# A two-block transformer kernel on one core: the context work is spread over six experts instead of five, and the gate chain of every expert is cut into two column parts

## The chip, the cores and the metric

The kernel is one launch on one core of a Trainium2 chip. The metric is the time of an execution on the device in microseconds (us), as the median of several runs. TensorE (PE in the profile) multiplies matrices, VectorE (DVE) and ScalarE (ACT) do the elementwise work, GpSimd (POOL) prepares small selection tables, and SyncE (SP) issues nearly every load of weights.

## The reference, cut to what matters

Two blocks of a model run one behind the other on 256 tokens of width 1024, in float32. The first ends in a layer of 16 experts. Each expert takes its 32 best tokens and computes a gated MLP with a hidden width of 2816:

```python
def run_expert(args):
    wg, wu, wd, ie, ge = args
    xe = h[b_rows, ie]
    he = jax.nn.silu(xe @ wg) * (xe @ wu)
    return (he @ wd) * ge[..., None].astype(h.dtype)
```

The second block has a latent path and a context path. The context path does not need the first block: it projects 256 context tokens down (`w_dq`, `w_dkv`), normalises them by their root mean square, projects them up (`w_uq`, `w_ukv`), attends over itself with 8 heads, goes through `w_o`, a gate and a LayerNorm, and then through an MLP of hidden width 4096 (`mlp_w1`, `mlp_w2`).

```python
q = _rms_norm(h @ w_dq, q_norm) @ w_uq
kv = _rms_norm(c_kv, kv_norm) @ w_ukv
out_c = _block_attention(qc[:, :, :, None], kc, vc, scale) @ w_o
```

## The kernel before, in words

All weights come through one ring of 8 slots of 1536 KB in the on-chip memory. SyncE issues the loads in the order in which `plan` was called. The load of piece n waits until TensorE has released piece n - 8 (`released`), and TensorE waits until a piece has landed (`arrived`). Because the order is fixed, a piece whose slot is held holds up every load behind it.

An expert has 24 pieces. Pieces 0 to 15 are rows of `w_gate` and `w_up` in turn (128 x 2816 floats, 1408 KB each), pieces 16 to 22 are three chunks of `w_down` each (1536 KB) and piece 23 is the last chunk (512 KB). That is 33,792 KB, or 34.6 MB, for an expert. `expert_pe` multiplies pieces 0 to 15 (the gate phase), then waits for the gate chain: ScalarE takes exp(-gate), VectorE adds 1, takes the reciprocal and multiplies twice (`expert_act`, `expert_dve`), TensorE transposes the result in six parts and ScalarE and VectorE copy these out. Then come the eight pieces of `w_down` (the down phase), with the gathering of the next expert's tokens behind piece 17, then the scatter product with `gs`, and VectorE adds that to `x` before the next gate phase may write the same banks.

The context path is done beside the experts. After each gate or up piece i of expert e, TensorE calls `context(e, i)`, which runs a part of the context work. ScalarE and VectorE take their shares of it in program order between two experts' chains, so what stands there must be over before the next chain starts. `CTX_AFTER` says behind which piece the context weights are loaded. Before the change the parts are: transposes and down projections in expert 0, with the norm and its transposes at its end; both up projections in expert 1; all eight attention units in expert 2; `w_o` and the LayerNorm in expert 3; the second gate and modulation in expert 4. `LEAD` is the number of such experts that are written out straight (5). The next 8 experts run in a loop of pairs, with 4 pieces of the context MLP of 1024 KB each inside each expert; then one expert stands straight and the last two run in a loop of their own.

The weights of context parts are 2048 KB (`dq`), 1280 KB (`dkv`), 3072 KB (`uq`), 2048 KB (`ukv`) and 4096 KB (`o`).

Of the kernel before, what the change touches and what calls it, by code (L numbers as in the profile page):

```python
# [120 lines left out]
def build(nc, A):  # L121
    ctx = ExitStack()
    with nc.Block(no_gpsimd_drain=True) as block, ctx:
# [264 lines left out]
        class Attention:  # L388
# [68 lines left out]
            def act(self, act):  # L457
                for u, unit in enumerate(self.units):
# [10 lines left out]
                    last.then_inc(exp_done.sem, 1)  # L469

            def dve(self, dve, own, tally):
                def top(u):
# [24 lines left out]
                for u, unit in enumerate(self.units):  # L497
# [19 lines left out]
                    if u >= 1:  # L517
                        results(u - 1)
                results(len(self.units) - 1)
# [709 lines left out]
        def mlp_piece(layer, w, g):  # L1229

            if w == 1:
# [32 lines left out]
        finals = Loop([lambda m, i=i: moe_piece(m + FINAL, i) for i in range(PIECES)], N_EXPERTS - FINAL)  # L1264
# [233 lines left out]
        class LatentAttention:  # L1498
# [110 lines left out]
            def act_down(self, act):  # L1609

                cq, ckv = self.buf["cq"], self.buf["ckv"]
                self.run_t.ev(act, "act")
                self.run_d.ev(act, "act")
                self.run_d.finished(act)
                rms_act(act, self.a, self.v, [cq[:, 0, :], cq[:, 1, :], ckv[:, 0, 0:KV_RANK], ckv[:, 1, 0:KV_RANK]],
                        view(self.buf["cqT"], 1, 1024)[:, 0, :], 0)
                self.run_c.ev(act, "act")
# [6 lines left out]
            def dve_down(self, dve):  # L1624
                cq, ckv, kpe, v = self.buf["cq"], self.buf["ckv"], self.buf["kpe"], self.v
                self.run_t.ev(dve, "dve")
                self.run_d.ev(dve, "dve")
                self.run_d.finished(dve)
# [14 lines left out]
                self.run_c.ev(dve, "dve")  # L1643
# [22 lines left out]
            def pe_q(self, pe):  # L1666
                self.run_c.finished(pe)
                self.run_uq.pe(pe)

            def pe_kv(self, pe):  # L1670
                self.run_uq.finished(pe)
                self.run_ukv.pe(pe)
# [43 lines left out]
        moe_used = sem("moe_piece_used")  # L1716
        xe_ready, gs_ready = sem("xe_ready"), sem("gs_ready")
        own_ready, weighed_ready, gathered_out = \
            sem("own_ready"), sem("weighed_ready"), sem("moe_gathered")
        e_exp, e_h, e_tr, e_trA, e_trV = (sem(f"moe_{n}") for n in ("exp", "h", "tr", "trA", "trV"))  # L1720
# [3 lines left out]
        def expert_pe(pe, e, piece, used, between):  # L1724
# [18 lines left out]
            pe.wait_ge(e_h, e + 1)  # L1743
            for i in range(6):
                at = ps[:, 3, P * i:P * i + P] if i < 4 else ps[:, 0, P * (i - 4):P * (i - 4) + P]
                src = hg[:, i:512:4] if i < 4 else hg[:, 508 + i:768:2]
                last = nc.tensor.transpose(at, src, ident)  # L1747
            last.then_inc(e_tr, 1)
            pe.wait_ge(e_trA, e + 1)
            pe.wait_ge(e_trV, e + 1)  # L1750
            for i in range(2 * KC, PIECES):
                w = piece(i)
                c0 = 3 * (i - 2 * KC)
                for half in range(2):
                    for c in range(c0, min(c0 + 3, FCH)):
# [5 lines left out]
                        last = nc.tensor.matmul(ps[32 * j:32 * j + 32, 1 + half, :], hgT[:, at:at + 32],  # L1761
# [23 lines left out]
        def expert_act(act, e):  # L1785
            act.wait_ge(moe_used, e * PIECES + 2 * KC)
            nc.scalar.activation(eg[:, 0:512], ps[:, 0, :], ACT.Exp, scale=-1.0)
            nc.scalar.activation(eg[:, 512:768], ps[:, 2, 0:256], ACT.Exp, scale=-1.0).then_inc(e_exp, 1)
            act.wait_ge(e_tr, e + 1)
            nc.scalar.activation(hgT[:, 0:512], ps[:, 3, :], ACT.Identity).then_inc(e_trA, 1)  # L1790
            act.wait_ge(moe_used, e * PIECES + PIECES)
            nc.scalar.activation(ye[:, 0:512], ps[:, 1, :], ACT.Identity).then_inc(e_yA, 1)

        def expert_dve(dve, e):
            dve.wait_ge(e_exp, e + 1)
# [3 lines left out]
            dve.wait_ge(e_own, e * 4 + 2)  # L1799
# [19 lines left out]
        def _(pe):  # L1819
# [7 lines left out]
            def context(e, i):  # L1827
# [17 lines left out]
                elif e == 2 and i % 2 == 1:  # L1845
                    next(units)
                    if i == 15:
                        next(units, None)
# [70 lines left out]
            with pe.Fori(0, N_EXPERTS - FINAL) as m:  # L1919
                def piece(i):  # L1920
                    return slot(finals.arrived(pe, m, i), SLOT)
# [613 lines left out]
```

## Time and profile before

| what | value |
|---|---|
| time, median of 3 runs | 2593.07 us (2590.96 to 2593.77) |
| profiled execution | 2594.86 us, span 2593.1 us |
| TensorE busy | 2194.9 us, 85% of the span |
| VectorE busy | 529.0 us, 20% |
| ScalarE busy | 237.3 us, 9% |
| bytes moved | 786.11 MB, mean 303 GB/s |

The span is the time from the first to the last record of the profile, and the execution's own time is 1.8 us longer. The first expert begins at about 225 us and the last one ends at about 1681 us. Busy shares are means over stages that have different limits, so the stages are looked at one by one below.

### The profile page before, as it was taken

Reading aid. Unit: us, or ns where it says so; the run is one execution under the profiler, and the core shown is the slowest. Engines: PE = TensorE matmul, PEld = TensorE weight load, DVE = VectorE, ACT = ScalarE, POOL = GpSimd, SP = SyncE. Lnnn points to the kernel's source line nnn. Section 1 sums busy time; section 2 is a strip of 40 time slices with the busy share of each in tenths; the row PEclk is TensorE's granted clock in tenths of the full one; section 3 lists DMA queues with packets and bytes.
Section 4 is the critical chain, followed back from the end, with each engine's and each line's share of the span. In section 5 each row is a group of like instructions: output and inputs, shape, how many; then the busy total and the mean of one; then the engine's idle time right before and its main releaser. Section 6 shows DMA issues by size and latency. Waiting matters only on the chain.

```text
span 2593.1 us, 27853 instructions
## 1 busy us (share of the span) xinstructions
PE 2194.9 (85%) x11996; PEld 1173.0 (45%) x11996; DVE 529.0 (20%) x986; ACT 237.3 (9%) x536; POOL 37.9 (1%) x109
## 2 busy tenths in 40 slices
PE   7987789778778878987988566599899999989998
PEld 6444354323334334433433122255466665445665
DVE  1332222331110111011011301124310030163002
ACT  1221111100000000000000000012110000061000
POOL 0000000000000000000000000000020000000000
PEclk9997899889889889888989998899999999999999
DMA  8866999999999999999999999964194431124440
GB/s 312 339 245 250 391 383 424 376 413 381 420 412 414 416 420 420 407 421 420 400 420 420 425 424 425 418 257 183 71 291 160 146 122 65 73 74 146 156 152 33
DMA packets 146560, 786.11 MB, mean 303 GB/s; under 512 B 11187, under 2 KB 66202, under 8 KB 93522
## 3 DMA queue, kind: packets, MB, share of 16 engines
q1 hardware_dynamic: 140104, 774.50, 74.4%
q10 hardware_dynamic: 6346, 9.95, 1.2%
q8 instruction: 92, 1.51, 0.2%
q14 instruction: 18, 0.15, 0.0%
HBM read 783.34 MB, written 6.12 MB: 304 GB/s over the span
## 4 chain that ended last, share of the span: by engine, by line
PE 72%; DMA 14%; DVE 9%; issue 3%; ACT 2%; SPq 1%; ACTq 0%; DVEq 0%
PE ps L285 14%; PE ps L2154 9%; PE ps L2161 8%; PE ps L1761 8%; DMA ring<-in_w_up 8%; PE ps L1733 6%; DMA ring<-in_mlp_w 5%; PE ps L318 4%; PE ps L1910 4%; PE ps L1738 3%; DVE expert_work L1798 3%; PE ps L1902 2%; PE ps L1769 2%; PE ps L415 2%; PE ps L1781 2%
## 5 line engine op out<-in xcount | busy, mean ns | idle before, releaser
L1733 PE MATMUL ps<-ring,xe 128*32 128x512 f32 x2048 | 304.4, 660 | 116.2 <-DMA ring<-in_w_up 43.1
L1761 PE MATMUL ps<-ring,expert_work 128*32 128x512 f32 x1408 | 212.1, 708 | 11.0 <-ACT expert_work L1790 11.0
L1738 PE MATMUL ps<-ring,xe 128*32 128x256 f32 x2048 | 206.4, 469 | 0.0
L1733 PEld LDWEIGHTS ps<-ring,xe 128*32 128x32 f32 x2048 | 63.2, 116 | 226.5 <-issue 91.8
L1738 PEld LDWEIGHTS ps<-ring,xe 128*32 128x32 f32 x2048 | 76.8, 114 | 173.7 <-issue 173.7
L1747 PE MATMUL ps<-cst,expert_work 128*128 128x128 f32 x96 | 24.9, 431 | 148.2 <-DVE expert_work L1804 148.2
L1761 PEld LDWEIGHTS ps<-ring,expert_work 128*32 128x32 f32 x1408 | 57.1, 124 | 145.6 <-issue 128.0
L1910 PE MATMUL ps<-ring,c_qT 128*128 128x512 f32 x256 | 114.1, 598 | 6.9 <-DMA ring<-in_mlp_w 6.9
L1902 PE MATMUL ps<-hT,ring 128*128 128x256 f32 x512 | 114.8, 382 | 4.3 <-DMA ring<-in_mlp_w 4.3
L2154 PE MATMUL ps<-mlp_x_hT,ring 128*128 128x256 f32 x512 | 114.2, 383 | 1.9 <-DVE mlp_x_hT L366 1.9
L2154 PE MATMUL ps<-mlp_n_hT,ring 128*128 128x256 f32 x512 | 112.6, 379 | 1.8 <-DVE mlp_n_hT L366 1.8
L2161 PE MATMUL ps<-ring,mlp_n_h 128*128 128x512 f32 x256 | 111.8, 592 | 0.0
L2161 PE MATMUL ps<-ring,mlp_x_h 128*128 128x512 f32 x256 | 111.8, 592 | 0.0
L1902 PEld LDWEIGHTS ps<-hT,ring 128*128 128x128 f32 x512 | 96.0, 190 | 26.2 <-DMA ring<-in_mlp_w 7.5
L2154 PEld LDWEIGHTS ps<-mlp_x_hT,ring 128*128 128x128 f32 x512 | 98.4, 192 | 20.5 <-issue 7.3
L2154 PEld LDWEIGHTS ps<-mlp_n_hT,ring 128*128 128x128 f32 x512 | 97.2, 190 | 19.9 <-issue 7.3
L1747 PEld LDWEIGHTS ps<-cst,expert_work 128*128 128x128 f32 x96 | 18.5, 221 | 157.5 <-DVE expert_work L1804 157.5
L285 PE MATMUL ps<-na_hT,ring 128*128 128x256 f32 (+1 forms) x256 | 82.8, 486 | 1.5 <-ACT na_hT L354 1.5
L1798 DVE RECIPROCAL expert_work<-expert_work 128x768 f32<-128x768 f32 x16 | 79.2, 4953 | 0.6
L1910 PEld LDWEIGHTS ps<-ring,c_qT 128*128 128x128 f32 x256 | 47.3, 190 | 70.1 <-issue 70.1
L2008 DVE TENSOR_TENSOR c_qT<-c_qT 128x512 f32<-128x512 f32 x16 | 11.1, 693 | 316.0 <-ACT c_qT L1976 316.0
L2161 PEld LDWEIGHTS ps<-ring,mlp_n_h 128*128 128x128 f32 x256 | 48.6, 190 | 56.1 <-issue 55.5
(399 smaller groups left out, 2139.7 us busy)
## 6 DMA issues: line engine op xcount, KB each, us to landing
ring<-in_w_gate SPq DMA_DIRECT2D x128, 1408.0 KB, 16.2
ring<-in_w_up SPq DMA_DIRECT2D x128, 1408.0 KB, 16.1
ring<-in_w_down SPq DMA_DIRECT2D x112, 1536.0 KB, 23.2
ring<-in_mlp_w SPq DMA_DIRECT2D x96, 1024.0 KB, 8.8
ring<-in_ada_w SPq DMA_DIRECT2D x32, 1536.0 KB, 12.4
ring<-in_w_in SPq DMA_DIRECT2D x8, 1536.0 KB, 18.6
ring<-in_na_w_qkv SPq DMA_DIRECT2D x12, 1024.0 KB, 8.6
ring<-in_w_down SPq DMA_DIRECT2D x16, 512.0 KB, 23.4
```

Source lines behind the costliest of these rows:

```text
L285: last = nc.tensor.matmul(bank[0:rows, lo:hi], lhsT, rhs, start=start, stop=stop)
L318: last = nc.tensor.matmul(self.part(i), lhsT, rhs, start=(k == 0 and i % self.per == 0), stop=(k == depth - 1), skip_group_check=True)
L415: last = nc.tensor.matmul(ps[:, self.bank + u % 2, lo:hi], lhsT, rhs, start=start, stop=stop, skip_group_check=True)
L1733: nc.tensor.matmul(ps[32 * j:32 * j + 32, up, :], xe[:, k, :], w[:, :, 4 * j:4 * j + 4], start=(k == 0), stop=(k == KC - 1))
L1738: last = nc.tensor.matmul(ps[32 * j:32 * j + 32, 2, 256 * up:256 * up + 256], xe[:, k, :], two, start=(k == 0 and not up), stop=(k == KC - ...
L1761: last = nc.tensor.matmul(ps[32 * j:32 * j + 32, 1 + half, :], hgT[:, at:at + 32], w[:, (c - c0) * D + 512 * half:(c - c0) * D + 512 * hal ...
L1769: nc.tensor.matmul(ps[:, 3, lo:hi], lhsT, rhs, start=start, stop=stop)
L1798: nc.vector.reciprocal(eg[:, 0:768], eg[:, 0:768]).then_inc(e_own, 1)
L1902: last = nc.tensor.matmul(ps[:, 3, S * fc:S * fc + S], w1[:, k, fc * P:(fc + 1) * P], buf["hT"][:, k, :], start=(k == 0), stop=(k == KC - 1))
L1910: last = nc.tensor.matmul(ps[:, CB[2 * t + half], :], m_h1[:, g, S * fc + t * P:S * fc + (t + 1) * P], w2[:, fc, 512 * half:512 * half + 512],
L2154: last = nc.tensor.matmul(ps[:, g % 2, S * fc:S * fc + S], w1[:, k, fc * P:(fc + 1) * P], hT[:, k, :], start=(k == 0), stop=(k == KC - 1))
L2161: last = nc.tensor.matmul(ps[:, 4 + 2 * t + half, :], h1[:, g, fc, t * P:(t + 1) * P], w2[:, fc, 512 * half:512 * half + 512], start=False ...
```

## The change

- `LEAD` is 6. The parts of the context work stand behind other pieces: `dkv` at (0, 12) instead of (0, 11), the norm's transposes at (1, 1) instead of (0, 15), the up projections of q in two parts at (1, 4) and (1, 7), those of k and v in two parts at (1, 12) and (1, 15), the attention units at five places in expert 2 and three in expert 3, `w_o` in expert 4, the second gate in expert 5.
- The norms stand behind the gate chains. `expert_act` and `expert_dve` take a function `beside`, which is run after the chain and the gathering, and ahead of the copy of the expert's output to `ye`. The root mean square norm runs there in expert 0 and the LayerNorm in expert 4.
- The gate chain is in two column parts, 512 and 256 columns wide, each with its own count of `e_exp` and `e_h`. TensorE transposes the first four parts and starts on `w_down`; the last two are transposed ahead of piece 19, and their copy (`e_trV`) is waited for ahead of piece 21.
- The halves of the down product change banks (1 and 0 instead of 1 and 2).
- The last two experts are written out straight.

```diff
-        LEAD, PAIRS = 5, GROUPS // 4
-        CTX_AFTER = {(0, 8): ("dq",), (0, 11): ("dkv",), (1, 2): ("uq",), (1, 8): ("ukv",),
-                     (3, 6): ("o0",), (3, 9): ("o1",), (3, 12): ("o2",)}
+        LEAD, PAIRS = 6, GROUPS // 4
+        CTX_AFTER = {(0, 8): ("dq",), (0, 12): ("dkv",), (1, 4): ("uq",), (1, 12): ("ukv",),
+                     (4, 2): ("o0",), (4, 6): ("o1",), (4, 10): ("o2",)}
...
+        UNITS = [(2, i) for i in (3, 6, 9, 12, 15)] + [(3, i) for i in (2, 5, 8)]
...
-            pe.wait_ge(e_h, e + 1)
-            for i in range(6):
-                at = ps[:, 3, P * i:P * i + P] if i < 4 else ps[:, 0, P * (i - 4):P * (i - 4) + P]
-                src = hg[:, i:512:4] if i < 4 else hg[:, 508 + i:768:2]
-                last = nc.tensor.transpose(at, src, ident)
+            pe.wait_ge(e_h, e * 2 + 1)
+            for i in range(4):
+                last = nc.tensor.transpose(ps[:, 3, P * i:P * i + P], hg[:, i:512:4], ident)
             last.then_inc(e_tr, 1)
             pe.wait_ge(e_trA, e + 1)
-            pe.wait_ge(e_trV, e + 1)
             for i in range(2 * KC, PIECES):
                 w = piece(i)
+                if i == 2 * KC + 3:
+                    pe.wait_ge(e_h, e * 2 + 2)
+                    for n in range(2):
+                        last = nc.tensor.transpose(ps[:, 2, P * n:P * n + P], hg[:, 512 + n:768:2], ident)
+                    last.then_inc(e_tr2, 1)
+                elif i == 2 * KC + 5:
+                    pe.wait_ge(e_trV, e + 1)
...
-            nc.vector.tensor_scalar(eg[:, 0:768], eg[:, 0:768], 1.0, None, ALU.add).then_inc(e_own, 1)
-            dve.wait_ge(e_own, e * 4 + 1)
-            nc.vector.reciprocal(eg[:, 0:768], eg[:, 0:768]).then_inc(e_own, 1)
...
+            for n, (lo, hi, gate, up) in enumerate(((0, 512, ps[:, 0, :], ps[:, 1, :]),
+                                                    (512, 768, ps[:, 2, 0:256], ps[:, 2, 256:512]))):
+                part = eg[:, lo:hi]
+                dve.wait_ge(e_exp, e * 2 + (n + 1))
+                nc.vector.tensor_scalar(part, part, 1.0, None, ALU.add).then_inc(e_own, 1)
+                dve.wait_ge(e_own, e * 6 + (3 * n + 1))
+                nc.vector.reciprocal(part, part).then_inc(e_own, 1)
+                dve.wait_ge(e_own, e * 6 + (3 * n + 2))
+                nc.vector.tensor_tensor(part, gate, part, ALU.mult).then_inc(e_own, 1)
+                dve.wait_ge(e_own, e * 6 + (3 * n + 3))
+                nc.vector.tensor_tensor(part, up, part, ALU.mult).then_inc(e_h, 1)
+            dve.wait_ge(e_tr2, e + 1)
+            nc.vector.tensor_copy(hgT[:, 512:768], ps[:, 2, 0:256]).then_inc(e_trV, 1)
             dve.wait_ge(gathered_out, e + 2)
...
+            if beside:
+                beside(dve)
             dve.wait_ge(moe_used, e * PIECES + PIECES)
...
-            lat.dve_down(dve)
-            expert_dve(dve, 0)
-            lat.dve_up(dve)
+            lat.dve_first(dve)
+            expert_dve(dve, 0, lat.dve_norm)
+            lat.run_c.ev(dve, "dve")
+            lat.run_uq.ev(dve, "dve")
+            lat.run_ukv.ev(dve, "dve")
             expert_dve(dve, 1)
```

On VectorE this stood in expert 3 between the last two evacuations of `w_o` and the copy of the transposed part (cx is the context stream, c_cq the loaded gain and shift, expert_work the gate buffer):

```order
L1483 SCALAR_TENSOR_TENSOR cx<-cx,ps 128x512
L801 BN_STATS stats_c<-cx 128x6 x2
L802 BN_AGGR stats_c<-stats_c 128x2
...
L812 TENSOR_TENSOR cx<-cx,c_cq 128x1024
L1796 TENSOR_SCALAR expert_work<-expert_work 128x768
L1798 RECIPROCAL expert_work<-expert_work 128x768
L1800 TENSOR_TENSOR expert_work<-ps,expert_work 128x512
L1801 TENSOR_TENSOR expert_work<-ps,expert_work 128x256
L1803 TENSOR_TENSOR expert_work<-ps,expert_work 128x512
L1804 TENSOR_TENSOR expert_work<-ps,expert_work 128x256
L1806 COPY expert_work<-ps 128x256
```

Now the same engine has this in expert 4, from the second part of the gate chain to the copy of the expert's output:

```order
L1829 TENSOR_SCALAR expert_work<-expert_work 128x256
L1831 RECIPROCAL expert_work<-expert_work 128x256
L1833 TENSOR_TENSOR expert_work<-ps,expert_work 128x256
L1835 TENSOR_TENSOR expert_work<-ps,expert_work 128x256
L1837 COPY expert_work<-ps 128x256
L1348 TENSOR_TENSOR xe<-ps,vcol 128x256
L1840 COPY gs<-ps 128x256
L811 BN_STATS stats_c<-cx 128x6 x2
...
L822 TENSOR_TENSOR cx<-cx,c_cq 128x1024
L1844 COPY expert_work<-ps 128x512
L1847 TENSOR_TENSOR x<-ps,x 128x1024 x2
```

The LayerNorm has moved from ahead of a gate chain to between the gathering and the output copy of the next expert.

On TensorE the end of expert 0's gate phase and its down phase read like this before (ring is the weight slots, c_cq and c_qpe hold the normalised context projections):

```order
L1738 MATMUL ps<-ring,xe 32x256 x4
L283 MATMUL ps<-cst,c_cq 128x128 x8
L283 MATMUL ps<-cst,c_qpe 128x128 x6
L1747 MATMUL ps<-cst,expert_work 128x128 x6
L1761 MATMUL ps<-ring,expert_work 32x512 x12
L1769 MATMUL ps<-chosen,h 128x32 x16
L1771 MATMUL ps<-cst,weighed 128x128 x2
L1761 MATMUL ps<-ring,expert_work 32x512 x32
L1781 MATMUL ps<-expert_work,gs 128x512 x4
```

The same place of TensorE now:

```order
L1762 MATMUL ps<-ring,xe 32x256 x4
L1769 MATMUL ps<-cst,expert_work 128x128 x4
L1789 MATMUL ps<-ring,expert_work 32x512 x12
L1797 MATMUL ps<-chosen,h 128x32 x16
L1799 MATMUL ps<-cst,weighed 128x128 x2
L1789 MATMUL ps<-ring,expert_work 32x512 x6
L1777 MATMUL ps<-cst,expert_work 128x128 x2
L1789 MATMUL ps<-ring,expert_work 32x512 x26
L1809 MATMUL ps<-expert_work,gs 128x512 x4
```

The 14 transposes of the norm's result are gone from the end of the gate phase (they stand behind the second piece of expert 1), and two of the six chain transposes stand inside the down phase.

## Rows read from the trace of the kernel before

**Rows 1.** Page, busy share of the DMA engines in 40 slices of the span.

```profile
DMA  8866999999999999999999999964194431124440
```

**Rows 2.** Windows cut at the reciprocals of experts 0 to 5, 12 to 14: engines, clock, DMA, GB/s.

```profile
core 0: us, PE busy (x) PEld busy (x) DVE busy (x) ACT busy (x) POOL busy (x), PEclk, DMA share, GB/s
281.90:377.70 95.80, 83.06 (x528) 44.43 (x528) 18.00 (x25) 7.70 (x17) 1.29 (x5) 0.93 0.91 374
377.70:472.00 94.30, 81.02 (x552) 38.72 (x552) 27.56 (x53) 10.23 (x36) 1.29 (x5) 0.91 1.01 424
472.00:573.20 101.20, 79.61 (x488) 34.27 (x488) 29.34 (x39) 6.97 (x12) 1.29 (x5) 0.90 0.95 392
573.20:652.80 79.60, 56.94 (x432) 23.12 (x432) 14.52 (x19) 4.71 (x9) 1.29 (x5) 0.90 0.93 382
...
748.60:1403.90 655.30, 547.68 (x3416) 262.17 (x3416) 92.19 (x99) 22.83 (x42) 9.05 (x35) 0.91 1.01 415
...
1484.50:1566.10 81.60, 49.84 (x392) 17.35 (x392) 11.75 (x12) 2.07 (x4) 1.29 (x5) 0.92 1.01 425
```

**Rows 3.** Windows around the stretches with less traffic, same columns.

```profile
290.00:310.00 20.00, 18.39 (x127) 7.95 (x126) 1.87 (x4) 1.19 (x2) 1.29 (x5) 0.84 0.81 316
...
335.00:345.00 10.00, 10.00 (x72) 6.61 (x74) 0.85 (x2) 0.77 (x2) 0.00 (x0) 1.00 0.40 143
...
480.00:500.00 20.00, 18.39 (x130) 8.32 (x129) 1.87 (x4) 1.19 (x2) 1.29 (x5) 0.90 0.73 283
...
580.00:605.00 25.00, 21.75 (x136) 9.85 (x136) 3.42 (x7) 1.19 (x2) 1.29 (x5) 0.87 0.76 287
```

**Rows 4.** Timeline of expert 1's chain and down phase: start, duration, engine, line, what.

```profile
376.23 0.60 ACT L1787 ACTIVATE expert_work<-ps 128x512 f32<-128x512 f32 x1 [3.06 <-PE ps L1738]
...
377.14 0.56 DVE L1796 TENSOR_SCALAR expert_work<-expert_work 128x768 f32<-128x768 f32 x1 [3.70 <-ACT expert_work L1788]
377.74 4.95 DVE L1798 RECIPROCAL expert_work<-expert_work 128x768 f32<-128x768 f32 x1
...
383.33 0.41 DVE L1801 TENSOR_TENSOR expert_work<-ps,expert_work 128x256 f32<-128x256 f32 x1
...
384.86 1.55 PE L1747 MATMUL ps<-cst,expert_work 128*128 128x128 f32 x6 [8.69 <-DVE expert_work L1804]
...
387.10 5.99 PE L1761 MATMUL ps<-ring,expert_work 128*32 128x512 f32 x24 [0.69 <-ACT expert_work L1790]
...
404.16 0.69 DVE L1811 COPY expert_work<-ps 128x512 f32<-128x512 f32 x1 [6.33 <-PE ps L1761]
...
411.18 1.12 PE L1733 MATMUL ps<-ring,xe 128*32 128x512 f32 x8 [2.50 <-issue]
```

**Rows 5.** Timeline of TensorE: two gate pieces, two attention units, one part of w_o.

```profile
342.50 1.14 PE L1733 MATMUL ps<-ring,xe 128*32 128x512 f32 x8
...
344.01 1.15 PE L1733 MATMUL ps<-ring,xe 128*32 128x512 f32 x8
...
424.42 0.70 PE L415 MATMUL ps<-kTc,c_qT 128*128 128x256 f32 x2
...
431.55 0.70 PE L415 MATMUL ps<-kTc,c_qT 128*128 128x256 f32 x2
...
521.63 10.57 PE L318 MATMUL ps<-ring,c_qT 128*128 128x512 f32 x24
```

**Rows 6.** Timeline of SyncE's issues of loads at the up projection of q.

```profile
320.23 0.33 SPq L243 DMA_DIRECT2D ring<-in_w_gate  x1
341.09 0.80 SPq L243 DMA_DIRECT2D ring<-in_mla_w_ukv  x2
```

**Rows 7.** Window over the context LayerNorm on VectorE.

```profile
561.99:572.74 10.75, 1.73 (x20) 0.38 (x12) 10.06 (x15) 2.36 (x4) 0.00 (x0) 0.69 1.01 423
```

**Rows 8.** Windows over the last expert's chain and down phase, and in expert 5.

```profile
1645.90:1673.90 28.00, 18.55 (x128) 8.48 (x128) 8.74 (x9) 1.47 (x3) 0.00 (x0) 0.76 1.01 412
770.00:775.00 5.00, 5.00 (x32) 1.25 (x25) 0.16 (x1) 0.00 (x0) 0.83 (x3) 0.58 0.90 339
```

More of the change, by code:

```diff
@@ L457, in act, with act_units @@
             def act(self, act):
+                for _ in self.act_units(act):
+                    pass
+            def act_units(self, act):
                 for u, unit in enumerate(self.units):
@@ L469, in act, with dve_units @@
                     last.then_inc(exp_done.sem, 1)
+                    yield u
             def dve(self, dve, own, tally):
+                for _ in self.dve_units(dve, own, tally):
+                    pass
+            def dve_units(self, dve, own, tally):
                 def top(u):
@@ L1263, in build @@
         FINAL = AFTER_PAIRS + 1
-        finals = Loop([lambda m, i=i: moe_piece(m + FINAL, i) for i in range(PIECES)], N_EXPERTS - FINAL)
+        plan_expert(FINAL)
         ids_x = {}
@@ L1918, in _ @@
             straight(AFTER_PAIRS)
-            with pe.Fori(0, N_EXPERTS - FINAL) as m:
-                def piece(i):
-                    return slot(finals.arrived(pe, m, i), SLOT)
-                def used(i):
-                    finals.uses(i, moe_used, FINAL * PIECES + i + 1, PIECES)
-                expert_pe(pe, m + FINAL, piece, used, lambda i: None)
-            finals.end()
+            straight(FINAL)
         @block.sync
@@ L1954, in _ @@
             nc.scalar.activation(small[:, 63:64], zeros[:, 0:1], ACT.Identity).then_inc(e_sc, 1)
-            lat.act_down(act)
-            expert_act(act, 0)
-            lat.act_up(act)
-            expert_act(act, 1)
-            lat.att.act(act)
-            expert_act(act, 2)
+            lat.act_first(act)
+            expert_act(act, 0, lat.act_norm)
+            lat.run_c.ev(act, "act")
+            lat.run_uq.ev(act, "act")
+            lat.run_ukv.ev(act, "act")
+            expert_act(act, 1)
+            lat.run_q.ev(act, "act")
+            units = lat.att.act_units(act)
+            for at in UNITS:
+                if at == (3, 2):
+                    expert_act(act, 2)
+                next(units)
+            next(units, None)
             lat.att.finished(act)
@@ L1986, in _ @@
             nc.vector.memset(small[:, 62:63], 0.0).then_inc(xe_ready, 1)
-            lat.dve_down(dve)
-            expert_dve(dve, 0)
-            lat.dve_up(dve)
-            expert_dve(dve, 1)
-            lat.att.dve(dve, dve_own, dve_count)
-            expert_dve(dve, 2)
+            lat.dve_first(dve)
[3 more added lines that the diff above has]
+            lat.run_ukv.ev(dve, "dve")
+            expert_dve(dve, 1)
+            lat.run_q.ev(dve, "dve")
+            units = lat.att.dve_units(dve, dve_own, dve_count)
+            for at in UNITS:
+                if at == (3, 2):
+                    expert_dve(dve, 2)
+                next(units)
+            next(units, None)
             run_g1.ev(dve, "dve")
```

103 lines of the change are left out of this document (54 added, 49 removed).

## The prediction

> **What bounds the kernel now.** I read the page's slices first, then windows of one expert each, then shorter windows where the traffic sinks, and last the timeline of the engines inside them. In the slices the reader should see that the DMA engines are busy at nine tenths for some 22 slices in a row [rows 1]. That stretch is the experts, 225 to 1681 us. There the weights' transfer sets the pace: an expert alone in straight code takes 81.6 us at 425 GB/s while TensorE is busy 49.8 us of it [rows 2]. 34.6 MB at 424 to 425 GB/s are 81.5 us, so this expert is nothing but its transfer. For such a stretch, work that TensorE saves is worth nothing by itself. What counts is how long the transfers stand still, and they stand still only when all 8 slots are full and TensorE is behind.
>
> They do in the first experts. I compare each window with what its weights need at 424 GB/s. Expert 1 (with uq and ukv, 39.8 MB, 94 us) took 95.8 us, expert 2 (81.5 us) took 94.3, expert 3 (with w_o, 38.8 MB, 91.5 us) took 101.2, and expert 4 (81.5 us) took 79.6 because it found a full ring [rows 2]. TensorE explains these: a gate piece costs it 1.51 us [rows 5], 16 of them 24.2, and from the end of the gate phase to the next one's first product pass 34.95 us (376.23 to 411.18) [rows 4]. So an expert alone needs 59.1 us of TensorE's line, waits for its chain included. A unit of attention costs (431.55 - 424.42) - 2 x 1.51 = 4.1 us [rows 5]; eight of them make expert 2 some 93 us against 81.5 of transfer.
>
> The stretches in which traffic sinks are four [rows 3]. Their loss against 424 GB/s: 20 x (424 - 316)/424 = 5.1 us at 290, 10 x 281/424 = 6.6 us at 335, 20 x 141/424 = 6.7 us at 480, and 25 x 137/424 = 8.1 us at 580. The sum is 26.5 us. The first, third and fourth come just after a gate chain, when TensorE has released nothing for over ten microseconds. The second comes where the slots of uq are held: SyncE waits from 320.23 to 341.09, 20.9 us, for their release [rows 6].
>
> **The change part by part.** All the bytes stay the same and in nearly the same order. So the end of the experts moves by the idle time of the transfers that is removed, and no more.
>
> *Gate chain.* It takes 10.9 us from 376.23 to 387.10 [rows 4]. With the first part alone on the way, VectorE starts about 0.3 us earlier (one Exp instead of two), the addition drops by a third of 0.56 (0.2), the reciprocal by a third of 4.95 (1.65), the two narrow products go (0.45 each with their gaps, 0.9), and four transposes replace six (a third of 1.55, 0.5). That is 3.5 us per expert, and leaves 7.4. The second part costs VectorE about 0.2 + 1.65 + 0.9 = 2.75 us beside the first down pieces (5.99 us for two [rows 4], then the gathering), so it is ready before piece 19. Its cover is those 6 us; without it TensorE would wait 3 us. Sixteen times 3.5 would be 56 us, but behind full queues it is worth nothing where the transfer sets the pace.
>
> *Spreading.* TensorE's need per expert after the change, from 59.1 - 3.5 = 55.6 us: expert 1 keeps both up projections, 95.8 - 3.5 plus about 1 for the norm's transposes (the 1.1 of qpe go) = 93 against 94 of transfer; expert 2 has five units, 55.6 + 20.5 + 2 = 78 against 81.5; expert 3 three units and the gate with its transposes, 55.6 + 12.3 + 5 = 73 against 81.5; expert 4 has w_o in parts of 24, 24 and 16 records, 55.6 + 10.57 x 64/24 = 84 [rows 5]; expert 5 about 65 against 81.5. None is above its transfer any more. So I count the dips at 290, 480 and 580 as gone: 5.1 + 6.7 + 8.1 = 19.9 us.
>
> *Held slots.* uq's slots are now held from (1, 4) to the end of (1, 7): the same 20.9 us and three gate pieces between, 4.5 us more. Before them TensorE is a few microseconds less late. I keep this dip at 6.6 us. Its bounds are 0 (TensorE arrives early and the queue never runs out) and 6.6 + 4.5 = 11.1.
>
> *Norms.* The LayerNorm occupies VectorE for 10.75 us [rows 7]. It stood ahead of expert 3's chain, and now it stands ahead of the copy of expert 4's output, and TensorE's scatter and the next gate phase are queued behind that copy. VectorE idles 6.33 us ahead of that copy [rows 4], and now starts about 1.3 us later because the two transposes stand ahead of piece 19. That leaves 5 us, so the scatter is some 6 us late: 84 + 6 = 90 us against 91.5 of transfer. It costs nothing on the path, and up to 6 if expert 4 came in late. The root mean square norm in expert 0 is about 6 us of short steps against the same 5 us: at most 1, set at 0.
>
> *Pairs.* Seven windows in the loop take 655.3 us at 415 GB/s [rows 2]. If they ran at 419, as good ones do, 655.3 x 4/419 = 6.3 us would go. A part is a dip such as 339 GB/s at 770 us, where TensorE runs at 0.58 of its clock, near its 1.2 GHz level, well after the chain [rows 8]. A chain of 7.4 us leaves more room. I take half, 3.1; bounds 0 and 7.
>
> *Last expert.* Behind it the path is no longer the transfer. But its down pieces land at 412 GB/s over 28.0 us, from 1645.9 to 1673.9 [rows 8], which is 11.5 MB, exactly its w_down. TensorE, 3.5 us earlier, would wait for the last pieces. I take 1.5 us; bounds 0 and 3.5.
>
> *Restarts.* The losses in [rows 3] hold whatever it costs to fill the queue again. The Trainium skill (DMA: Bandwidth & Descriptors, Anatomy of one DMA) puts a fixed cost of about 2.0 us on each DMA, mostly its completion. By it three removed stops would give another 6 us or so, and the sum would be near 30. The windows already count the slow restart (143 GB/s over 10 us) [rows 3], so nothing is added here.
>
> **Sum.** 19.9 + 3.1 + 1.5 = 24.5 us. The profiled execution took 2594.9 us with its span of 2593.1 and would come to 2570.4. It lay 1.8 above the median of 2593.07, so the median should come to **2568.6**.
>
> **The rivals.**
> - *Less comes back (0.17).* Expert 1 stands at 93 against 94 us, so any microsecond more there keeps TensorE behind and a dip stays after its chain. With uq's hold at 11.1 instead of 6.6 and one dip of 5 to 7 us kept, the gain is 24.5 - 4.5 - 6 = 14: 2579. For it speaks that expert 1 still has the most context work; against it the 3.5 us of the chain.
> - *More comes back (0.20).* uq's dip goes too (6.6), and the pairs lose all 6.3 and the last expert gives 3.5: 19.9 + 6.6 + 6.3 + 3.5 = 36, so 2557. For it speaks that expert 0 leaves TensorE earlier by the norm; against it that the slots are held longer.
> - *The change doesn't do what it says (0.03).* TensorE would wait at piece 19 for the second part or at 21 for its copy, as VectorE is late. Then the chain is moved and not shortened, the dips at 290 and 580 stay (the latter for the LayerNorm), and what goes is the one at 480, 6.7 us, less 4.5 for the longer hold: 2 us, 2591.
> - *Slower (0.04).* The spread experts leave TensorE waiting between pieces; if its clock then fell to 1.2 GHz in the gate phases of experts 1 to 5, each microsecond of its work would cost another. It decides at 24.5 us of TensorE work at the lower level that is not so now; all of expert 1's 35 us of projections would give 2593 + 10 = 2604. Against it: the straight expert, where TensorE waits for nearly every piece, has a granted clock of 0.92 [rows 2]. The Trainium skill (TensorE: Matmul & The Clock Gate, HAM oscillation) tells of a kernel that restarted at the lower clock after each wait for its weights. Here the trace does not bear it out.
>
> **How the numbers follow.** My own case has 0.56 and a range of 2561 to 2576 (pairs 0 to 7, hold 0 to 11, last expert 0 to 3.5, not all at one end). The range for 8 in 10 takes in both neighbours: 2554 to 2583. A measurement of this kernel tells about 0.2%, 5 us, from no change. Faster by more than that: 0.56 + 0.17 + 0.20 = 0.93, less 0.01 of the low rival's tail, 0.92. The third rival is mostly within 0.2%: with that tail 0.04. Slower: 0.04.
>
> **What would show it.** From the end of a gate phase to the first down product 7.4 us in all 16 experts. No window of 20 us after a chain in experts 0 to 4 below 400 GB/s; one dip of some 10 us in expert 1. Reciprocals of experts 2 and 3 less than 94.3 and 101.2 us behind the one before, that of expert 4 more than 79.6. A wait of TensorE for the output copy of about 6 us more in expert 4, without a dip. The reciprocal of expert 15 at about 1624 instead of 1647.5. The forecast is wrong if TensorE in experts 2 and 3 does not come to wait for pieces, or if the loop of pairs gives back time.

## The result and the profile after

The changed kernel took 2581.85 us as the median of 14 executions (2571.45 to 2590.35), against 2593.18 us for the kernel before (14 executions, 2588.63 to 2598.20). The ratio is 0.9961, 95% interval 0.9952 to 0.9969. Forecast were 2568.6 us in 2554 to 2583, a gain of 24.5 us; measured is a gain of 11.3. The direction holds, and the time lies just inside the range for 8 in 10; it lies outside the range of the forecast's own case (2561 to 2576), and more than half of the gain is missing. The profiled execution after took 2582.17 us with a span of 2580.1, so 13.0 us less than the span before.

First the windows by expert, cut at the reciprocals of the first column part, the answer to [rows 2]:

```profile
core 0: us, PE busy (x) PEld busy (x) DVE busy (x) ACT busy (x) POOL busy (x), PEclk, DMA share, GB/s
277.80:389.20 111.40, 94.07 (x534) 46.76 (x534) 21.02 (x38) 13.78 (x30) 1.29 (x5) 0.88 0.87 361
389.20:470.20 81.00, 71.03 (x500) 31.97 (x500) 22.73 (x40) 7.93 (x26) 1.29 (x5) 0.96 1.00 422
470.20:549.00 78.80, 63.97 (x484) 29.31 (x484) 20.32 (x35) 7.15 (x21) 1.29 (x5) 0.96 1.01 424
549.00:642.20 93.20, 79.64 (x456) 30.80 (x456) 17.38 (x22) 2.06 (x4) 1.29 (x5) 0.95 1.01 423
642.20:726.00 83.80, 59.30 (x432) 23.70 (x432) 24.66 (x33) 7.47 (x12) 1.29 (x5) 0.94 1.01 424
821.70:1475.60 653.90, 551.24 (x3416) 256.04 (x3416) 94.40 (x112) 22.82 (x42) 9.04 (x35) 0.95 1.01 417
```

From the second row on every expert runs at the pace of its weights, 422 to 424 GB/s. The first row, from expert 0's reciprocal to expert 1's, holds everything that is still lost: 111.4 us instead of the 93 to 94 forecast, and instead of 95.8 before. The last row is the seven windows of the loop of pairs, 653.9 us against 655.3.

The stretches behind the chains of experts 0 to 4, the answer to the dips of [rows 3], same columns:

```profile
285.00:305.00 20.00, 20.00 (x120) 8.37 (x113) 3.56 (x14) 3.25 (x9) 1.29 (x5) 0.70 1.00 413
395.00:415.00 20.00, 18.71 (x125) 7.72 (x124) 3.44 (x7) 1.16 (x2) 1.29 (x5) 0.89 1.01 427
476.00:496.00 20.00, 19.20 (x125) 7.78 (x124) 3.02 (x7) 0.67 (x2) 1.29 (x5) 0.87 1.01 423
555.00:575.00 20.00, 19.31 (x124) 7.81 (x124) 2.75 (x6) 0.60 (x1) 1.29 (x5) 0.88 1.01 424
648.00:668.00 20.00, 19.31 (x125) 7.83 (x124) 8.99 (x17) 2.08 (x3) 1.29 (x5) 0.90 1.01 424
```

The three dips that the forecast counted as gone are gone. The next windows, same columns, show where traffic still sinks:

```profile
330.00:345.00 15.00, 15.00 (x91) 9.39 (x90) 1.54 (x3) 0.77 (x2) 0.00 (x0) 1.00 0.64 271
345.00:360.00 15.00, 12.41 (x92) 7.07 (x91) 0.85 (x2) 0.77 (x2) 0.00 (x0) 1.00 0.53 204
360.00:375.00 15.00, 10.55 (x44) 7.49 (x45) 1.27 (x3) 1.15 (x3) 0.00 (x0) 0.77 1.02 429
375.00:390.00 15.00, 12.83 (x70) 5.07 (x68) 3.09 (x5) 3.73 (x6) 0.00 (x0) 1.00 0.80 323
```

Against 424 GB/s these lose 15 x 153/424 = 5.4 us and 15 x 220/424 = 7.8 (13.2 from 330 to 360), and 15 x 101/424 = 3.6: 16.8 us, all in expert 1, where 6.6 were forecast. SyncE's issues and its waits, by what it waited for (total, times, longest), say why; they answer to [rows 6]:

```profile
325.36 0.33 SPq L243 DMA_DIRECT2D ring<-in_w_gate  x1
351.06 0.33 SPq L243 DMA_DIRECT2D ring<-in_w_up  x1
351.43 0.43 SPq L243 DMA_DIRECT2D ring<-in_w_gate  x1
352.31 0.88 SPq L243 DMA_DIRECT2D ring<-in_mla_w_ukv  x2
...
362.60 0.33 SPq L243 DMA_DIRECT2D ring<-in_w_down  x1
387.86 2.38 SPq L243 DMA_DIRECT2D ring<-in_w_down  x5
```

```profile
engine line waited for: us in total, times, longest us
SPq L243 <- PE ps L285: 50.3, 2, 25.4
```

SyncE stands still for 25.4 us while uq's two slots are held, and again for 24.9 (362.60 to 387.86) while those of ukv are. Line 285 is the context projections' product. TensorE in the same stretch:

```profile
340.40 10.63 PE L285 MATMUL ps<-c_cq,ring 128*128 128x256 f32 x48
350.96 1.14 PE L1757 MATMUL ps<-ring,xe 128*32 128x512 f32 x8
...
352.48 1.14 PE L1757 MATMUL ps<-ring,xe 128*32 128x512 f32 x8
...
353.98 1.15 PE L1757 MATMUL ps<-ring,xe 128*32 128x512 f32 x8
...
357.54 1.12 PE L1757 MATMUL ps<-ring,xe 128*32 128x512 f32 x8 [1.83 <-DMA ring<-in_w_up]
...
360.83 1.11 PE L1757 MATMUL ps<-ring,xe 128*32 128x512 f32 x8 [1.58 <-DMA ring<-in_w_gate]
...
364.43 0.67 PE L285 MATMUL ps<-c_qpeT,ring 128*128 128x256 f32 x2 [1.90 <-DMA ring<-in_mla_w_ukv]
366.82 5.43 PE L285 MATMUL ps<-c_qpeT,ring 128*128 128x256 f32 x12 [1.72 <-DMA ring<-in_mla_w_ukv]
```

Six pieces lay landed behind uq's two in the ring. Three of them are used up inside the hold, so when uq is released only three are left. TensorE is through with them at 355.5 and then waits for every load, 7.0 us in four waits. Before, all six stood behind the release.

### The profile page after: what moved, and what is told of

Its sections match the earlier page's. It is cut to its first block, busy times and chain, and to the rows that moved or that the text cites. A ratio compares the mean times of both kernels' runs of the same rounds, so it can differ in the third digit from the quotient of the medians.

```text
span 2580.1 us, 27920 instructions
## 1 busy us (share of the span) xinstructions
PE 2227.2 (86%) x11996; PEld 1171.1 (45%) x11996; DVE 534.1 (21%) x1018; ACT 236.8 (9%) x536; POOL 37.8 (1%) x109
## 4 chain that ended last, share of the span: by engine, by line
PE 71%; DMA 15%; DVE 7%; issue 2%; ACT 2%; SPq 2%; ACTq 0%; DVEq 0%
PE ps L285 14%; PE ps L1789 9%; PE ps L2197 9%; PE ps L2204 9%; DMA ring<-in_mlp_w 7%; DMA ring<-in_w_up 6%; PE ps L1757 5%; PE ps L318 4%; PE ps L1947 4%; PE ps L1762 3%; PE ps L1797 2%; PE ps L415 2%; DVE expert_work L1831 2%; PE ps L1809 2%; PE ps L1939 2%
## 5 line engine op out<-in xcount | busy, mean ns | idle before, releaser
L1757 PE MATMUL ps<-ring,xe 128*32 128x512 f32 x2048 | 297.9, 641 | 114.8 <-DMA ring<-in_w_up 41.1
L1789 PE MATMUL ps<-ring,expert_work 128*32 128x512 f32 x1408 | 247.4, 708 | 11.0 <-ACT expert_work L1818 11.0
L1757 PEld LDWEIGHTS ps<-ring,xe 128*32 128x32 f32 x2048 | 61.1, 113 | 226.6 <-issue 97.6
L1762 PEld LDWEIGHTS ps<-ring,xe 128*32 128x32 f32 x2048 | 73.5, 111 | 168.3 <-issue 168.3
L2197 PEld LDWEIGHTS ps<-mlp_n_hT,ring 128*128 128x128 f32 x512 | 97.2, 190 | 19.9 <-issue 7.3
L1769 PE MATMUL ps<-cst,expert_work 128*128 128x128 f32 x64 | 18.1, 436 | 96.5 <-DVE expert_work L1835 96.5
L1831 DVE RECIPROCAL expert_work<-expert_work 128x512 f32<-128x512 f32 (+1 forms) x32 | 81.7, 2553 | 1.1
L2052 DVE TENSOR_TENSOR c_qT<-c_qT 128x512 f32<-128x512 f32 x16 | 11.1, 693 | 322.9 <-ACT c_qT L2011 322.9
L1809 PE MATMUL ps<-expert_work,gs 128*128 128x512 f32 x128 | 60.3, 614 | 17.8 <-DVE expert_work L1844 17.8
## 6 DMA issues: line engine op xcount, KB each, us to landing
ring<-in_w_up SPq DMA_DIRECT2D x128, 1408.0 KB, 17.8
```

The source lines that it names most:

```text
L1757: nc.tensor.matmul(ps[32 * j:32 * j + 32, up, :], xe[:, k, :], w[:, :, 4 * j:4 * j + 4], start=(k == 0), stop=(k == KC - 1))
L1762: last = nc.tensor.matmul(ps[32 * j:32 * j + 32, 2, 256 * up:256 * up + 256], xe[:, k, :], two, start=(k == 0 and not up), stop=(k == KC - ...
L1789: last = nc.tensor.matmul(ps[32 * j:32 * j + 32, 1 - half, :], hgT[:, at:at + 32], w[:, (c - c0) * D + 512 * half:(c - c0) * D + 512 * hal ...
L1809: last = nc.tensor.matmul(ps[:, 2 * t + half, :], gs[:, t * P:(t + 1) * P], ye[:, 512 * half:512 * half + 512], start=True, stop=True)
L1831: nc.vector.reciprocal(part, part).then_inc(e_own, 1)
L2197: last = nc.tensor.matmul(ps[:, g % 2, S * fc:S * fc + S], w1[:, k, fc * P:(fc + 1) * P], hT[:, k, :], start=(k == 0), stop=(k == KC - 1))
```

## The experiments

Loss is what the 5 us windows from 235 to 690 us show below 424 GB/s, summed, where a window above 424 counts against it (before 27.7, after 17.8). Loss, waits and the reciprocal of expert 15 are those of one profiled execution. That reciprocal leaves out what varies behind it in unchanged work: from it to the end of the span pass 942.2 us in the profile after and 938.9 in its second profile. Waits are the longest of SyncE for line 285, in order. The kernels were timed on different chips, each beside the kernel before, whose median there was 2591.7 us for uq whole to spread only, 2592.6 for both by heads to after again, and 2590.2 for the last two. Across these groups the ratio is what compares.

| kernel | waits of SyncE, us | loss, us | reciprocal of expert 15 | median, us | ratio, interval |
|---|---|---|---|---|---|
| before | 20.5, 13.6 | 27.7 | 1647.5 | 2593.2 | |
| after | 25.4, 24.9 | 17.8 | 1637.9 | 2581.9 | 0.9961 (0.9952 to 0.9969) |
| uq whole | 20.5, 22.8 | 11.1 | 1629.0 | 2577.1 | 0.9943 (0.9930 to 0.9956) |
| old places | 20.5, 13.6 | 13.1 | 1632.2 | 2579.1 | 0.9950 (0.9937 to 0.9963) |
| chain only | 20.5, 13.6 | 20.0 | 1637.0 | 2584.2 | 0.9962 (0.9948 to 0.9977) |
| spread only | 25.4, 23.0 | 13.8 | 1630.2 | 2585.8 | 0.9975 (0.9965 to 0.9985) |
| both by heads | at most 10.2 | 4.7 | 1624.5 | 2571.8 | 0.9922 (0.9896 to 0.9949) |
| both whole | 20.5, 18.1 | 9.7 | 1628.9 | 2576.4 | 0.9938 (0.9915 to 0.9960) |
| longer hold | 33.6, 23.9 | 19.1 | 1638.7 | 2584.6 | 0.9972 (0.9954 to 0.9989) |
| after again | 25.4, 24.9 | 17.6 | 1637.5 | 2583.7 | 0.9962 (0.9948 to 0.9977) |
| uq by heads | 10.2 twice, 18.4 | 7.8 | 1628.9 | 2575.0 | 0.9936 (0.9923 to 0.9948) |
| by heads, one-part chain | at most 10.2 | 4.9 | 1625.9 | 2573.4 | 0.9935 (0.9921 to 0.9949) |

Theory: the slots of uq and ukv are held while TensorE uses up what lies behind them, and SyncE, which issues in a fixed order, stands still for longer than the loads under way last. Rival: expert 1 has more TensorE work than its transfer covers, whatever is held.

**uq whole.** uq's products together behind gate piece 4, ukv as in the change.

```diff
-                    lat.pe_q(pe, 0, 4)
-                elif at == (1, 7):
-                    lat.run_uq.pe(pe, 4)
+                    lat.pe_q(pe)
```

> The changed kernel, but the up projection of q runs in one piece at (1, 4) instead of at (1, 4) and (1, 7). Held slots (first theory): the two slots of uq are held 21 us instead of 25.7, and three more gate pieces are landed behind them when TensorE goes on, so the two dips of expert 1 (16.8 us of lost transfer in the changed kernel) shrink to about 8 to 10 and the time comes to some 2574 to 2576. Too much work in expert 1 wherever it stands (rival): the work is the same, so the dips stay at 16 to 17 us and the time at 2582.

Measured 2577.13 us. The first wait falls by the 4.9 us of the three gate pieces and the loss by 6.7. It is the same work in the same expert, so the rival alone cannot make this difference. In this execution expert 0's reciprocal was also 4.2 us earlier than in the profile after (273.62 against 277.79), so its mark at expert 15 flatters it; from the one reciprocal to the other pass 4.7 us less than after, and the median is 4.7 us below that of the change. The time is 1 us above what was expected, and its interval still overlaps that of the change.

**Old places.** uq behind piece 2 and ukv behind piece 8 of expert 1, both whole, the rest as changed.

```diff
+        CTX_AFTER = {(0, 8): ("dq",), (0, 12): ("dkv",), (1, 2): ("uq",), (1, 8): ("ukv",),
```

> The changed kernel, with both up projections of expert 1 undivided and in their places of before, (1, 2) and (1, 8), loads as well. Held slots: one dip of 5 to 8 us is left, as in the kernel before, and the time comes to 2571 to 2574. Too much work in expert 1: 2580 or more.

Measured 2579.11 us. The second dip is gone, but the first is larger, 98 GB/s from 330 to 345. The median is between the two expected ranges, 2.7 us below that of the change with overlapping intervals. The wait at uq is 20.5 us as in the kernel before, and yet the dip is 15 x 326/424 = 11.5 us instead of 6.6, where 5 to 8 were expected. In its stead the dip behind expert 0's chain is nearly gone (409 GB/s from 290 to 310, 0.7 us against 5.1). So what the transfers won at 290 they lost again at uq.

**Chain only.** The kernel before with the two-part chain and nothing else of the change.

> The kernel before with nothing but the gate chain in two column parts. If the chain's 3.4 us per expert come back where TensorE is late (experts 0 to 3) and at the end, four times 3.4 less what the dips leave, plus about 3.5 behind the last expert, give 10 to 15 us: 2578 to 2583. If the shorter stop is given back by a longer stretch at the lower clock behind it (rival), the gain is 4 us or less: 2589 or more.

Measured 2584.15 us. The windows of [rows 3] in this kernel, same columns:

```profile
290.00:310.00 20.00, 19.11 (x122) 8.35 (x115) 1.78 (x4) 0.60 (x1) 1.30 (x5) 0.94 0.98 386
335.00:345.00 10.00, 10.00 (x81) 6.00 (x83) 0.85 (x2) 0.38 (x1) 0.00 (x0) 1.00 0.40 164
480.00:500.00 20.00, 17.96 (x114) 8.04 (x110) 2.88 (x5) 0.60 (x1) 1.30 (x5) 1.00 0.95 372
575.00:600.00 25.00, 22.32 (x132) 9.16 (x132) 4.50 (x9) 0.86 (x2) 1.30 (x5) 0.92 0.85 335
```

All three dips behind a chain shrink (316 to 386, 283 to 372, and 287 to 335 GB/s in windows of like length), and uq's does not: its 5 us windows from 330 to 360 lose 8.4 us against 6.5 before. The median is 1.2 us above the expected range, and far below the rival's 2589.

**Spread only.** The change with the one-part chain of before.

> The changed kernel with the gate chain in one part as before; the work is spread and the norms stand behind the chains. Held slots: the dips at 480 and 580 us are gone (14.8 us), expert 1 loses 17 to 20 us instead of 11.7, so the time is 2584 to 2590. If the spreading alone carries the change: 2582 or less.

Measured 2585.84 us in the median of 8 (2577.96 to 2589.34). The median is inside the expected range. The loss in expert 1 is not: 11.0 us in this profile, where 17 to 20 were expected, and less than the change's 16.8 with a first wait of the same 25.4 us. TensorE reached uq earlier here: SyncE's stop begins at 317.74 instead of 325.36. Expert 0's reciprocal came 3.7 us earlier, and its down phase was shorter (see the gate chain below). But the profile is of the fastest execution, 2577.96 us, and is no picture of the median. The chain alone is worth 0.38%, the spreading alone 0.25% and both together 0.39%. They do not add up, and what the spreading adds to the chain cannot be told from nothing: either one shrinks the same three dips (with the spreading alone 420, 387 and 422 GB/s at 290 to 310, 480 to 500 and 575 to 600), and neither takes away the holds.

**Both by heads.** `w_uq` and `w_ukv` of the context are each loaded as heads 0 to 3 and heads 4 to 7. Each piece is planned behind the gate piece at which its half is multiplied, and its one slot is released right there. The bytes and products are the same.

```diff
-        CTX_AFTER = {(0, 8): ("dq",), (0, 12): ("dkv",), (1, 4): ("uq",), (1, 12): ("ukv",),
+        CTX_AFTER = {(0, 8): ("dq",), (0, 12): ("dkv",), (1, 4): ("uqa",), (1, 7): ("uqb",), (1, 12): ("ukva",), (1, 15): ("ukvb",),
```

> The changed kernel with w_uq and w_ukv of the context each loaded as two pieces by heads (0 to 3, 4 to 7), so that each half's slot is given back right after its own products; the bytes and the products stay. Theory (the slots of uq stand held over three gate pieces while TensorE has none of the later pieces behind them): the dip at 335 and that at 380 shrink from 16.8 us together to 2 to 4, and the time is 12 to 15 us below that of the changed kernel, near 2568 to 2571. Rival (expert 1 simply holds more TensorE work than its transfer covers, whatever is held): the dips move but do not shrink below some 11 us, and the time is 2577 to 2582.

Measured 2571.79 us (2566.8 to 2578.94). Waits of SyncE, then windows, same columns as above:

```profile
SPq L243 <- PE ps L285: 33.8, 4, 10.2
```

```profile
330.00:345.00 15.00, 15.00 (x96) 10.35 (x95) 1.27 (x3) 1.15 (x3) 0.00 (x0) 1.00 1.01 421
345.00:360.00 15.00, 15.00 (x114) 9.08 (x113) 1.27 (x3) 0.99 (x3) 0.00 (x0) 1.00 1.00 395
360.00:375.00 15.00, 15.00 (x82) 7.75 (x81) 1.97 (x4) 2.42 (x6) 0.00 (x0) 1.00 1.02 425
375.00:390.00 15.00, 8.13 (x39) 2.89 (x37) 8.65 (x9) 2.45 (x4) 0.00 (x0) 0.77 0.98 401
```

Two waits of some 25 us have become four of at most 10.2, TensorE has no idle time between 330 and 375, and the loss falls from 17.8 to 4.7 (1.9 of it in these windows). The same TensorE work stands in the same expert, so the rival falls. The median is 11.95 us below that of the change on the same chip (five of its six executions are faster than every one of the twelve of the change), 0.8 above the expected range, and its reciprocal of expert 15 comes at 1624.48, where the forecast had put that of the change (about 1624). Loading by heads does two things at once: a hold is shorter, and it keeps one slot instead of two. Which of them counts for how much was not tried.

**Both whole.** Both up projections undivided, uq behind piece 4 and ukv behind piece 12.

```diff
-                    lat.pe_kv(pe, 0, MLA_HEADS)
-                elif at == (1, 15):
-                    lat.run_ukv.pe(pe, MLA_HEADS)
+                    lat.pe_kv(pe)
```

> The changed kernel with both up projections of the context undivided, uq after gate piece 4 and ukv after 12 of expert 1, as they stood before but for ukv's place. Theory (a hold across gate pieces costs): like the kernel with uq alone undivided (dip of 11.1 us) and without its second dip at 375 to 390, so loss 7 to 10 us and 2574 to 2577. Rival (too much work in expert 1): the same work in the same expert, so no gain over dividing; 2580 to 2582.

Measured 2576.40 us. The dip at 375 to 390 is gone (424 GB/s). The one at 330 to 360 stays, 282 and 328 GB/s in the two windows, 8.4 us. Time and loss are as expected. Against the change uq's wait is 4.9 us shorter and its dip 4.8 us smaller. Against old places the wait is the same, and the dip is 3.1 us smaller with uq two gate pieces later.

**Longer hold.** uq's second part behind piece 10 instead of 7.

```diff
-                elif at == (1, 7):
+                elif at == (1, 10):
```

> The changed kernel with the second part of uq after gate piece 10 instead of 7, so that its slots are held over six gate pieces instead of three: the suspected cost, made larger with the same work. Theory: SyncE's wait for uq's release grows from 25.7 us by 4 to 10 us, the loss of expert 1 from 16.8 to 21 or more, and the time to 2586 to 2591. Rival (too much work in expert 1): no change, 2580 to 2583.

Measured 2584.58 us: in the expected direction, and a miss in size. The wait grew as said:

```profile
SPq L243 <- PE ps L285: 57.5, 2, 33.6
```

```profile
330.00:345.00 15.00, 11.74 (x101) 5.47 (x94) 0.00 (x0) 0.38 (x1) 0.00 (x0) 1.00 0.49 207
345.00:360.00 15.00, 8.84 (x45) 6.32 (x47) 1.27 (x3) 0.77 (x2) 0.00 (x0) 0.80 0.47 184
```

The first dip is now 16.2 us against 13.1, but the median is only 0.8 above that of the change on the same chip, within what these runs can tell. In this profile TensorE also reached uq earlier: in expert 0's down phase (277 to 300 us) its granted clock was 0.85 against 0.63 in the second profile of the change, and SyncE's stop began at 318.05 instead of 325.08. So the stop, 8.2 us longer, ended only 1.2 us later (351.94 against 350.77). That hides a part of the longer hold in the profile. The loss in expert 1 is 18.6 us where 21 or more were expected. Why the median moved so little is not shown by this and stays open.

**After again.** The change as it is, with a second profile.

> The changed kernel as it is, beside the others on the same chip, and with a second profile of it. Both theories: 2581 to 2583, ratio to the kernel before 0.995 to 0.997, and the loss in expert 1 again between 14 and 18 us.

Measured 2583.74 us, a little above the expected median, and a ratio within the expected one. The windows repeat: 260, 217 and 329 GB/s in the three that lose. So the dips belong to the kernel and not to one execution.

**uq by heads.** As both by heads, for uq alone.

> The changed kernel with uq alone loaded in two pieces by heads, each slot given back after its own half; ukv stays as in the changed kernel (two pieces by rows, both held from gate piece 12 to behind 15). Theory (a hold across gate pieces costs, at each of the two places): the dip at 330 to 360 goes as in the kernel with both by heads, a dip of 2 to 4 us at 380 to 390 stays, loss 6 to 9 us, time 2 to 5 us above the kernel with both, 2573 to 2577. Rival (the dip of ukv was only what the late TensorE of the first hold left behind): no dip at 380 to 390, loss under 5.5, and 2571 to 2572.

Measured 2574.98 us. One window still loses, the one of ukv:

```profile
330.00:345.00 15.00, 15.00 (x97) 10.35 (x96) 1.09 (x3) 1.15 (x3) 0.00 (x0) 1.00 1.01 424
345.00:360.00 15.00, 15.00 (x115) 9.08 (x114) 1.03 (x3) 0.77 (x2) 0.00 (x0) 1.00 0.97 389
360.00:375.00 15.00, 15.00 (x88) 8.73 (x87) 1.97 (x5) 2.13 (x5) 0.00 (x0) 1.00 0.98 414
375.00:390.00 15.00, 8.13 (x30) 2.84 (x30) 9.08 (x10) 3.35 (x5) 0.00 (x0) 0.77 0.74 298
```

15 x 126/424 = 4.5 us. TensorE was not late here, and the dip is there all the same. So ukv's hold has a price of its own and is no remainder of the first. It is even larger than in the change (3.6) though the wait is shorter (18.4 us against 24.9): a likely reason, not shown, is that after a stop at uq many loads are still under way when ukv's begins.

**By heads, one-part chain.** As both by heads, with the chain of before.

> Both up projections by heads, but with the gate chain in one part as before the change (some 10.9 us instead of 7.4). Theory (TensorE in expert 1 has about as much work as its transfer covers, so each microsecond of the chain ahead of it still tells): a dip of 3 to 7 us more in experts 0 and 1, and 2575 to 2579. Rival (without held slots TensorE is ahead, and the chain is hidden as in an expert alone): loss as with the short chain, 3 to 6 us, and 2571 to 2574.

Measured 2573.40 us, and the loss is that of the short chain (4.9 against 4.7). That speaks for the rival of this experiment: with spread work and no long hold, the 3 us of the chain tell little or nothing, as its saving mostly comes back in the down phase (see the gate chain below). Between the two kernels lie 1.4 us at the reciprocal of expert 15 (1625.92 against 1624.48); counted from expert 0's reciprocal it is 1.1 us the other way (1347.5 against 1348.6). The ratios overlap (0.9935 and 0.9922).

## Why the forecast was wrong

**The step that failed** is the one on held slots: "I keep this dip at 6.6 us. Its bounds are 0 ... and 6.6 + 4.5 = 11.1." Three gate pieces between did lengthen the hold by 4.9 us, as the step said. But the value taken was the one of before, on the thought that "before them TensorE is a few microseconds less late". Measured are 13.2 us from 330 to 360, above the upper bound. And ukv was not costed at all. Its slots are held over gate pieces in the same way, behind (1, 12) and (1, 15), and that took 3.6 us more. Together it is 16.8 instead of 6.6, which is 10.2 of the 11.8 us by which the profiled execution misses its forecast (2582.17 against 2570.4).

The kernel with both whole divides these 10.2 us. Its dip at uq is 8.4 us and it has none at ukv. So 4.8 us come from uq's longer hold and 3.6 from ukv's. The other 1.8 (6.6 to 8.4) stand there with a hold no longer than before. They go with the failed thought: TensorE was not less late at uq. In the kernel before it started on uq at 320.1 us, now, two gate pieces (3.0 us) further on, at 325.2, and the transfers had lost nothing at 290 and so were further ahead.

What the loads under way still covered is the wait less the dip. It is 20.5 - 6.6 = 13.9 us before and 25.4 - 13.2 = 12.2 after, and over all kernels whose uq is not loaded by heads it goes from 8.8 (old places) to 17.4 (longer hold). So one dip can't be priced by its hold alone, nor by the dip of before. Undoing both holds by loading by heads brings the time to 2571.8 us, 3.2 above the forecast. The kernels with one of the two weights mended, or with shorter waits, lie between.

**Gate chain: the chain held, TensorE's saving did not.** Forecast 7.4 us from the gate phase's end to the first down product, measured 7.8, the same in expert 0 and in expert 15. These rows answer to [rows 4]:

```profile
276.70 0.60 ACT L1815 ACTIVATE expert_work<-ps 128x512 f32<-128x512 f32 x1 [8.55 <-PE ps L1762]
...
277.79 3.35 DVE L1831 RECIPROCAL expert_work<-expert_work 128x512 f32<-128x512 f32 x1
...
282.65 1.13 PE L1769 MATMUL ps<-cst,expert_work 128*128 128x128 f32 x4 [6.02 <-DVE expert_work L1835]
...
284.47 1.96 PE L1789 MATMUL ps<-ring,expert_work 128*32 128x512 f32 x8 [0.69 <-ACT expert_work L1818]
...
285.08 0.42 DVE L1835 TENSOR_TENSOR expert_work<-ps,expert_work 128x256 f32<-128x256 f32 x1
```

The second part is done at 285.5, long before its transposes at 299.4, so that rival did not happen. But the forecast took 3.5 us off TensorE's need in every expert, down to 55.6, and in experts 0 to 3 most of that did not come. TensorE's first down product of expert 1 and its first gate product of expert 2, after:

```profile
395.82 5.36 PE L1789 MATMUL ps<-ring,expert_work 128*32 128x512 f32 x24 [0.69 <-ACT expert_work L1818]
...
421.48 1.12 PE L1757 MATMUL ps<-ring,xe 128*32 128x512 f32 x8 [2.50 <-issue]
```

The first gate product of expert 1, in the kernel before and in the one after:

```profile
315.46 1.11 PE L1733 MATMUL ps<-ring,xe 128*32 128x512 f32 x8 [2.49 <-issue]
```

```profile
314.28 1.93 PE L1757 MATMUL ps<-ring,xe 128*32 128x512 f32 x8 [2.50 <-issue]
```

In expert 1 the stretch from the first down product to the next gate phase takes 25.7 us against 24.1 (387.10 to 411.18 in [rows 4]). In experts 0 to 3 it took 24.2, 24.1, 23.0 and 23.6 us before, and 29.8, 25.7, 26.1 and 27.4 after. In all eight profiles with the work spread and the chain in two parts it is 25.3 to 29.9, in the two with the one-part chain (spread only, and by heads with it) 23.0 to 24.4. So most of the 3 us of the chain come back behind it, and in expert 0 more than that. TensorE's first down product of expert 0 was 6.8 us earlier than before (284.47 against 291.24), and its first gate product of expert 1 only 1.2 (314.28 against 315.46). The two transposes explain half a microsecond. The granted clock has a part in expert 0 (0.79 in this stretch against 0.89 before), but hardly in expert 2 (0.92 against 0.94). What else makes the down phase longer stays open.

**Spreading: held** in that the dips at 290, 480 and 580 (19.9 us) are gone, though chain only shows that the chain shrinks them too, and old places that what is won at 290 is lost at uq. The windows behind these chains run at 413, 423 and 424 GB/s. The intervals forecast for the reciprocals of experts 2 and 3 (below 94.3 and 101.2) are 81.0 and 78.8, and that of expert 4 (above 79.6) is 93.2.

**Norms: held.** In expert 4 the LayerNorm stands ahead of the output copy, and TensorE's scatter waits 4.51 us for that copy instead of the 0.9 of other experts (3.6 us more, forecast about 6), with no dip:

```profile
671.93 0.68 DVE L1844 COPY expert_work<-ps 128x512 f32<-128x512 f32 x1
...
672.76 5.20 PE L1809 MATMUL ps<-expert_work,gs 128*128 128x512 f32 x8 [4.51 <-DVE expert_work L1844]
```

**Pairs: too large.** Forecast 3.1 us, in the profile 1.4. In the ten other profiles of changed kernels the seven windows take 653.3 to 657.2 us, with the one-part chain (653.4, 655.6) as with the two-part one, so no part of the chain in it can be seen, and most of the term was not there.

**Last expert: inside its bounds.** Behind the reciprocal of expert 15 the profile after is 3.4 us shorter than before (942.2 against 945.6). But the second profile of the same kernel is 6.8 us shorter than before, and that with the longer hold 1.6 longer, so the term of 1.5 is neither borne out nor refuted.

**Restarts: nothing was missing.** Between before and after the loss in the windows falls by 9.9 us, and the reciprocal of expert 15 comes 9.6 us earlier. With both by heads, where all four dips are gone, the loss falls by 23.0 us and the reciprocal comes 23.0 us earlier. There is no room for a further 2 us for each stop removed. The prediction worked these out from the fixed cost of about 2.0 us of a DMA, which the Trainium skill (DMA: Bandwidth & Descriptors, Anatomy of one DMA — SWDGE (gpsimd) path) gives for DMAs issued from GpSimd. The loads here are issued by SyncE, so the forecast was right to add nothing.

**The rivals.** The time lies by "less comes back" (2579), and half of that mechanism happened: the hold came at its upper bound and beyond. Its other half, a dip kept behind a chain, did not; ukv's stood in its place. The clock of the slower rival did not fall behind expert 1: the windows from its reciprocal on show 0.94 to 0.96, against 0.90 to 0.93 in [rows 2]. The window from expert 0's reciprocal to expert 1's shows 0.88 against 0.93, low in expert 0's down phase (0.70 from 285 to 305) and where TensorE waits for loads (0.77 from 360 to 375). At uq, from 330 to 360, it is 1.00.

## What to carry to other kernels

In a ring that is filled in a fixed order, ask of every consumer how long it holds a slot, and how many loads are still under way when it starts. The transfers lose the wait less what is under way. At uq a stop of 10.2 us cost about 1 us of transfer or less, 20.5 us cost 7 to 12, 25.4 us cost 13 (9.5 with TensorE earlier, in spread only), and 33.6 us cost 16. Spreading the up projections over more places without cutting their weights the same way made this worse (a loss of 17.6 us against 9.7 with both whole, medians 2583.7 and 2576.4 on the same chip). Laying out the loads so that each part has its own slot mended it (4.7 us, 2571.8). A dip that is removed lets the transfers run ahead, and the next hold then finds fewer loads under way, so dips can't be priced one by one. And when one price has been worked out for one held weight, look for every other weight that the same edit holds.

## What the runs showed of the hardware

The granted clock of the same instructions differs between executions. In expert 0 from the chain's start to 300 us, with the same program up to there, it was 0.63 in the second profile of the change and 0.85 in the profile with the longer hold. From 290 to 300 us, with TensorE busy throughout, it was 0.66 and 1.00; the first is a mix of the two levels, 1.2 and 2.4 GHz, the second is 2.4 GHz throughout. In both the chain of 7.8 us, in which TensorE has only four transposes, had come just before. The timed executions of the change (2571 to 2590 us) scattered more than those of the kernel before (2589 to 2598) on the first chip, but less on the chip of the second profile (2578 to 2589 against 2585 to 2609). What this clock in expert 0 does to the time was not tried.
